# Scan exponents from one masked product, gMLP setup inside the attention stage, and sample keys turned by DMA

**Profiler page.** One profiled execution on the slowest core, in us unless ns is written; L12 is line 12 of the kernel. 1 busy time (PEld: TensorE's weight loads), 2 busy tenths in 40 slices (PEclk: granted clock), 3 DMA queues, 4 the chain that ended last, 5 costly groups with the idle time before them and its releaser, 6 DMA issues.

```text
span 970.6 us, 19288 instructions; the slowest of 8 cores (960.0 to 970.6 us)
## 1 busy us (share of the span) xinstructions
PE 885.5 (91%) x6856; PEld 481.6 (50%) x6856; DVE 578.4 (60%) x984; ACT 514.0 (53%) x882; POOL 161.9 (17%) x192
## 2 busy tenths in 40 slices
PE   2788998998999999999998899999988999998986
PEld 1334544556656555555554345555543555444433
DVE  3679995716766658989867772462452633333332
ACT  3566877456777567877772125555761322322210
POOL 2300001011002100000002232100330234233300
PEclk9989999899999999999999899999998999999999
DMA  9962104529302403030102039854899389999841
GB/s 213 207 85 88 55 2 44 74 30 181 48 2 33 67 2 45 1 45 2 23 23 45 22 55 128 118 82 67 119 167 216 98 199 238 220 214 234 209 141 54
DMA packets 101576, 94.54 MB, mean 97 GB/s; under 512 B 6114, under 2 KB 83714, under 8 KB 101484
## 3 DMA queue, kind: packets, MB, share of 16 engines
q0 software_dynamic: 54832, 43.10, 34.2%
q1 hardware_dynamic: 46652, 50.22, 17.2%
HBM read 116.16 MB, written 20.24 MB: 141 GB/s over the span
## 4 chain that ended last, share of the span: by engine, by line
PE 64%; DMA 16%; DVE 8%; issue 5%; ACT 4%; SPq 1%; POOL 0%; DVEq 0%; ACTq 0%; POOLq 0%
PE pp L747 22%; PE pp L911 11%; PE pp L1159 8%; DMA o_ssm_s<-ar 6%; PE pp L975 4%; DMA ring<-w_in 3%; DMA o_ssm_s<-mix 3%; DMA ar<-c_utri_s 2%; DMA o_mk<-mix 2%; PE pp L877 2%; PE pp L1067 1%; DVE ar L1301 1%; PE pp L923 1%; PE pp L939 1%; PE pp L853 1%
## 5 line engine op out<-in xcount | busy, mean ns | idle before, releaser
L747 PE MATMUL pp<-hn,ring 128*128 128x512 bf16 (+1 forms) x1120 | 230.2, 358 | 9.8 <-ACT hn L1846 4.2
L747 PEld LDWEIGHTS pp<-hn,ring 128*128 128x128 bf16 x1120 | 97.0, 99 | 113.7 <-issue 17.4
L911 PE MATMUL pp<-hn,ring 128*128 128x512 bf16 (+1 forms) x640 | 124.6, 342 | 4.3 <-DVE mix L1546 1.8
L1357 DVE SCALAR_TENSOR_TENSOR mix<-pp,ar,mix 128x509 f32<-128x509 f32 (+1 forms) x144 | 97.4, 738 | 19.6 <-ACT mix L1856 19.1
L1159 PE MATMUL pp<-hn,mix 128*128 128x512 bf16 (+1 forms) x420 | 96.2, 381 | 0.0
L1713 DVE TENSOR_TENSOR ar<-pp,ar 128x512 f32<-128x512 f32 (+1 forms) x34 | 23.2, 690 | 115.8 <-PE pp L1159 105.6
L577 POOL TENSOR_TENSOR ar<-ar 128x1 f32<-128x1 f32 (+1 forms) x53 | 37.5, 708 | 308.8 <-DVE ar L1720 137.1
L911 PEld LDWEIGHTS pp<-hn,ring 128*128 128x128 bf16 x640 | 53.3, 98 | 60.5 <-issue 8.5
L1159 PE MATMUL pp<-ring,mix 128*128 128x512 bf16 (+1 forms) x300 | 74.7, 399 | 3.6 <-DVE mix L1822 3.6
L1159 PEld LDWEIGHTS pp<-hn,mix 128*128 128x128 bf16 (+1 forms) x420 | 41.8, 99 | 50.3 <-issue 1.9
L975 PE MATMUL pp<-ring,hn 128*128 128x512 bf16 (+1 forms) x272 | 61.5, 383 | 0.0
(11 more groups left out here) (301 smaller groups left out, 1605.1 us busy)
## 6 DMA issues: line engine op xcount, KB each, us to landing
ring<-w_in POOLq DMA_DIRECT2D x27, 512.0 KB, 11.0
ar<-x_p SPq DMA_DIRECT2D x20, 512.0 KB, 8.5
ar<-ck POOLq DMA_DIRECT2D x16, 512.0 KB, 7.0
ar<-cv POOLq DMA_DIRECT2D x16, 512.0 KB, 9.2
y_p<-ar SPq DMA_DIRECT2D x16, 512.0 KB, 5.6
mix<-x_p SPq DMA_DIRECT2D x12, 512.0 KB, 7.3
ar<-st_ssm SPq DMA_DIRECT2D x22, 256.0 KB, 8.2
o_ssm_s<-ar SPq DMA_DIRECT2D x22, 256.0 KB, 8.3
```

Source lines behind the costliest of these rows:

```text
L747: ins = e.matmul(bank(b)[:, 0:n], w[:, k, (c % 2) * 128:(c % 2) * 128 + 128], hnT[:, k, lo:lo + n], start=k == 0, stop=k == 7)
L911: ins = e.matmul(bank(b)[:, 0:n], w[:, k, (c % 2) * 128:(c % 2) * 128 + 128], hnT[:, k, lo:lo + n], start=k == 0, stop=k == 7)
L1357: e.scalar_tensor_tensor(to, row[:, 0:509 + kk] if q == 0 else row[:, kk:kk + 509], cwc[:, c, 1 + kk:2 + kk], to, ALU.mult, ALU.add).then_ ...
```

**Timings so far.**

| what | value |
|---|---|
| time, median of 3 (lowest, highest) | 973.31 us (969.12, 974.84) |
| span of the profiled execution, slowest core | 970.6 us |
| TensorE busy | 885.5 us (91%) |
| VectorE busy | 578.4 us (60%) |
| ScalarE busy | 514.0 us (53%) |
| GpSimd busy | 161.9 us (17%) |
| DMA queue of GpSimd's issues, share of 16 engines | 34.2% (43.10 MB) |
| DMA queue of SyncE's issues, share of 16 engines | 17.2% (50.22 MB) |

**Reference program.**

```python
# scan, per chunk of 128 tokens; acum is the cumulative sum of dt * a in the chunk
decay = exp(where(l >= s, acum[l] - acum[s], -inf))
y_diag = einsum('ls,ls,sp->lp', C @ B.T, decay, x * dt)
y_off = einsum('ln,pn,l->lp', C, h, exp(acum))      # h: state before the chunk
h = h * exp(acum[-1]) + einsum('ln,l,lp->pn', B, exp(acum[-1] - acum), x * dt)
# sample attention, per sequence: 4 tokens against a cache of 256 keys x 4 heads x 256
s = einsum('thd,mhd->htm', q, cache_mem_k) * 256 ** -0.5
```

**Modification.**

- Exponents. One product per half chunk gives the whole exponent acum[l] - acum[s] + ln dt[s], with -1e30 where l < s. Its operands St and Mv hold constant mask rows and, in their upper rows, the three bf16 parts of acum and of ln dt - acum; these are written to DRAM once (acw) and fetched for every two steps by SyncE. The first product row (R), the lift (L), ScalarE's first exponential and VectorE's product with it (E) are gone.
- The carried part. C times the state is now one product (U), which VectorE scales by exp(acum), and four products with the identity add it to the output.
- The product x * dt * exp(...) for the state's increment moves from VectorE to GpSimd.
- Sample keys. GpSimd issues casts of the keys from DRAM to DRAM (ckb, bf16) from step 22 of the scan on; SyncE fetches them with transposing DMAs, two samples ahead. TensorE's transposes and ScalarE's copies of them are gone.
- The gMLP's setup (J) and all v rows stand in the lists of the scan stage; the buffers are laid out anew, and all four lists are in another order.

```diff
-        def exponent_rows(n):
...
-            for h in range(8):
-                ins = e.matmul(bank(b, 2)[:, h * 128:(h + 1) * 128], sel3[0:96, g * 8 + h:g * 8 + h + 1].to_broadcast([96, 128]), Tr[0:96, t0:t0 + 128], start=h % 4 == 0, stop=True, skip_group_check=True)
+        def exponents(n):
+            u, c = n // 2 % 2, n % 2
+            pe.wait_ge(*H.at("ops%d" % u, n // 2))
...
+            for half in range(2):
+                ins = e.matmul(bank(b + half), St[0:91, u, c, half * 128:(half + 1) * 128], Mv[0:91, u, c, half * 512:(half + 1) * 512], start=True, stop=True)
-        def lift(n):
...
-            for half in range(2):
-                o = R[:, half * 512:(half + 1) * 512]
-                e.matmul(o, Tr[0:96, t0:t0 + 128], sel3[0:96, 16 + g * 8 + half * 4:20 + g * 8 + half * 4].unsqueeze(2).to_broadcast([96, 4, 128]), start=False, stop=True, skip_group_check=True)
-                ins = e.matmul(o, ident_b[:, :], below[:, :].unsqueeze(1).to_broadcast([128, 4, 128]), start=False, stop=True, skip_group_check=True)
+        def carried(n):
+            b = take((7,), ("off", n), (D, ("ssd", n, "offs")))
+            pe.wait_ge(*A.at("ssd", n, "hTb"))
+            e.matmul(bank(b), bcT[:, 2 * g + 1, i * 128:(i + 1) * 128], hTb[n % 2][:, :], start=True, stop=True).then_inc(*P.mark("ssd", n, "off"))
         def out(n):
...
-            for c in range(4):
-                for part, of in ((xsbm[n % 2], Gd[n % 2]), (hTb[n % 2], eR[n % 2])):
-                    for h in (2 * c, 2 * c + 1):
...
+            if i > 0:
+                pe.wait_ge(*D.at("ssd", n, "offs"))
+                for c in range(4):
+                    e.matmul(y[:, c * 128:(c + 1) * 128], offs[n % 2][:, c * 128:(c + 1) * 128], ident_b[:, :], start=False, stop=True, skip_group_check=True)
+            for h in range(8):
+                c, hh = h // 2, h % 2
+                ins = e.matmul(y[hh * 64:(hh + 1) * 64, c * 128:(c + 1) * 128], xsbm[n % 2][:, h * 64:(h + 1) * 64], G2[:, :, h, :],
+                               start=False, stop=True, skip_group_check=True)
...
+        def exponent_operands(b):
+            g, u, t0 = b // 8, b % 2, (b % 8) * 256
+            if b >= 2:
+                sp.wait_ge(*P.at("ssd", 2 * b - 3, "R"))
...
+            for half in range(2):
+                e.dma_start(out=St[64:88, u, :, half * 128:(half + 1) * 128], in_=acw[48 + g * 24:72 + g * 24, t0:t0 + 256].rearrange("r (c s) -> r c s", c=2)).then_inc(*H.mark("ops%d" % u, b))
+            for c in range(2):
+                for half in range(2):
+                    l0 = t0 + c * 128 + half * 64
+                    e.dma_start(out=Mv[88:91, u, c, half * 512:(half + 1) * 512].rearrange("j (h l) -> j h l", h=8),
+                                in_=acw[g * 24:g * 24 + 24, l0:l0 + 64].rearrange("(j h) l -> j h l", j=3)).then_inc(*H.mark("ops%d" % u, b))
...
+            elif name == "c":
+                e.dma_start(out=ckb[at[0]], in_=ck[at[0]]).then_inc(*W.mark("keys", at[0]))
...
+        def turned_keys(s):
+            sp.wait_ge(*W.at("keys", s))
...
+            else:
+                sp.wait_ge(*P.at("sk", s - 2, "s"))
+            e.dma_start_transpose(out=kTs[s % 2], in_=ckb[s]).then_inc(*H.mark("kT%d" % (s % 2), s))
...
-        def sample_keys(s):
-            pe.wait_ge(*W.at("K%d" % (s % 2), s))
-            for hb in range(2):
...
-                        ins = e.transpose(bank_bf(b)[:, c * 256 + mt * 128:c * 256 + (mt + 1) * 128], Kb[s % 2][:, mt, (4 * hb + c) * 128:(4 * hb + c + 1) * 128], ident_b[:, :])
```

More of the change, by code:

```diff
@@ L150, in build @@
     cwc = alloc(12 * 8).rearrange("p (c k) -> p c k", c=12)
-    Tr = alloc(2048, BF16)
     tk_at = top[0]
     tk = [alloc(272) for i in range(4)]
-    below = alloc(128, BF16)
     s1, lnd, wgt, dec = [t.rearrange("p (i h) -> p i h", i=17) for t in tk]
     hT = alloc(1024); hTb = [alloc(512, BF16) for i in range(2)]
+    eac = alloc(256).rearrange("p (i h) -> p i h", i=16)
+    St = alloc(4 * 256, BF16).rearrange("p (u c x) -> p u c x", u=2, c=2)
+    Mv = alloc(4 * 1024, BF16).rearrange("p (u c x) -> p u c x", u=2, c=2)
     ssd0 = top[0]
-    Gd = [alloc(1024, BF16) for i in range(2)]; eR = [alloc(1024, BF16) for i in range(2)]
+    Gd = [alloc(1024, BF16) for i in range(2)]; offs = [alloc(512, BF16) for i in range(2)]
     xsbm = [alloc(640, BF16) for i in range(2)]; xdtE = [alloc(512, BF16) for i in range(2)]
     cbm = alloc(128, BF16)
+    top[0] = max(top[0], ssd0 + 12224)
     bc0 = top[0]
@@ L222, in build @@
     k_at = top[0]
-    wf, rh2 = alloc(1024), alloc(1024)
+    top[0] = k_at + 8192
+    assert top[0] >= bc0 + 8192
+    WT = alloc(1024, BF16).rearrange("p (h t) -> p h t", h=8)
+    BD = alloc(512, BF16).rearrange("p (h t) -> p h t", h=8)
+    w4 = alloc(512)
+    wraw, wf, nb2, rh2 = [mixf[:, 4224 + i * 1024:5248 + i * 1024] for i in range(4)]
     fin = [vg[3][:, 0:512], vg[3][:, 512:1024]]
@@ L228, in build @@
     tmp = [alloc(512) for i in range(2)]
-    Kb = [view(k_at + i * 4096, 2048, BF16).rearrange("p (m e) -> p m e", m=2) for i in range(2)]
-    kTs = alloc(2048, BF16).rearrange("p (c m) -> p c m", c=8)
+    kTs = [view(k_at + i * 4096, 2048, BF16).rearrange("p (c m) -> p c m", c=8) for i in range(2)]
     S_all = alloc(512).rearrange("p (m s) -> p m s", m=2)
@@ L339, in build @@
[L339 to L342, removed]
@@ L391, in build @@
+        c.8 c.9 pow.1.1 pow.1.2 c.10 w.25 c.11 pow.1.3 w.26 c.12 c.13 r.2 c.14 r.1 w.27 r.3 c.15 r.0 r.4 r.5 r.6 r.7 r.8 r.9 r.11 r.12 r.10 r.16 r.14 r.15
+        r.13
+        """)
+    SYNC_SCAN = pieces("""
+        A.2 kv.0 kv.1 kv.2 A.3 kv.3 A.4 kv.4 kv.5 kv.6 A.5 kv.7 A.6 A.7 A.8 A.9 A.10 A.11 A.12 A.13 A.14 A.15 ssm gmlp gm
+        """)
     LAST_USE = {}
     for name, *at in PE_SCAN:
+        if name == "v":
+            for n in range(2):
+                LAST_USE[("v", 2 * (at[0] % 2) + n)] = ("v", V_TILES[at[0] // 2], at[0] % 2)
+        if name == "z":
+            LAST_USE[("z", 3)] = ("proj", "z", 7, at[0])
@@ L400, in build @@
     MG_PIECES = [it[1:] for it in ACT_SCAN if it[0] == "mg"]
+    LAST_TILE = V_TILES[[it[1] for it in DVE_SCAN if it[0] == "LS"][-1]]
     LAST_GATE = [it[1:] for it in DVE_SCAN if it[0] == "mg"][-1]
@@ L475, in sync_program, with final_states @@
-        sp.wait_ge(*P.at("gsetup", "gmw", 1))
-        sp.wait_ge(*P.at("gsetup", "bias", 1))
-        for dst, src in ((gg[0:64, :], gm_norm_g.partition_broadcast(64)), (gb[0:64, :], gm_norm_b.partition_broadcast(64))):
-            e.dma_start(out=dst, in_=src).then_inc(*H.mark("gm"))
+        def final_states():
+            for g in range(2):
+                sp.wait_ge(*A.at("ssd", "final", g))
+                e.dma_start(out=o_ssm_p[4 * g:4 * g + 4].rearrange("a p n -> p a n"), in_=fin[g].rearrange("p (a n) -> p a n", a=4)).then_inc(*O.mark("ssm"))
@@ new lines, in spatial_weights @@
+        def spatial_weights():
+            sp.wait_ge(*P.at("ssd", "final", 1))
+            sp.wait_ge(*D.at("ssd", 31, "gated"))
+            for dst, src in ((wraw[:].rearrange("p (h s) -> p h s", h=8), gm_w.rearrange("h t s -> t h s")), (sel4[0:4, :], c_sel4), (same2[0:64, :], c_same_s),
+                             (nb2[0:1, :], gm_norm_b), (nb2[1:2, :].rearrange("p (j t) -> p j t", j=8), c_utri[0:1, :].unsqueeze(1).to_broadcast([1, 8, 128])),
+                             (rh2[1:2, :].rearrange("p (j t) -> p j t", j=8), gm_bs.unsqueeze(0))):
+                e.dma_start(out=dst, in_=src).then_inc(*H.mark("gmlp"))
@@ new lines, in norm_rows @@
+        def norm_rows():
+            sp.wait_ge(*P.at("ssd", "final", 1))
+            sp.wait_ge(*P.at("ynorm", 1, 3, "sums"))
+            for dst, src in ((gg[0:64, :], gm_norm_g.partition_broadcast(64)), (gb[0:64, :], gm_norm_b.partition_broadcast(64))):
+                e.dma_start(out=dst, in_=src).then_inc(*H.mark("gm"))
+        for name, *at in SYNC_SCAN:
+            if name == "A":
+                exponent_operands(*at)
+            elif name == "kv":
+                kind, n, mt = MEMORY_ROWS[at[0]]
+                sp.wait_ge(*A.at("mem", kind, n, mt))
+                e.dma_start(out=(o_mk if kind == "mk" else o_mv)[mt * 128:(mt + 1) * 128, n * 512:(n + 1) * 512], in_=kv_st[at[0] % 2]).then_inc(*O.mark("mem%d" % (at[0] % 2), at[0]))
+            elif name == "ssm":
+                final_states()
+            elif name == "gmlp":
+                spatial_weights()
+            elif name == "gm":
+                norm_rows()
@@ L479, in sync_program @@
+        def turned_keys(s):
+            sp.wait_ge(*W.at("keys", s))
+            if s < 2:
+                sp.wait_ge(*P.at("ssd", "final", 1))
+                sp.wait_ge(*P.at("ynorm", 1, 3, "sums"))
+                sp.wait_ge(*D.at("gates", *LAST_GATE))
+            else:
+                sp.wait_ge(*P.at("sk", s - 2, "s"))
+            e.dma_start_transpose(out=kTs[s % 2], in_=ckb[s]).then_inc(*H.mark("kT%d" % (s % 2), s))
+        for s in range(2):
```

(164 more changed lines are left out.)

317 lines of the change are left out of this document (119 added, 198 removed).

**Effect.** The kernel now needs 2.5% less time.

| | before | after |
|---|---|---|
| time, median of 4 (lowest, highest) | 971.21 us (967.94, 974.84) | 947.41 us (946.13, 949.00) |
| ratio (95% interval) | | 0.9754 (0.9722 to 0.9785) |
| profiled execution, slowest core | 970.6 us | 947.5 us |
| fastest core of that execution | 960.0 us | 916.5 us |
| TensorE busy | 885.5 us | 854.1 us |

What follows compares the result with a forecast made beforehand. TensorE was taken to set the time, busy 885.5 of 970.6 us. Gains of about 23, 14, 4 and 4 us make 45; with 6 us of costs, 973.3 - 45 + 6 = 934 us, range 916 to 960.

Steps and rivals of the forecast that it cites:

- TensorE's freed time in the scan: Chunked scan: TensorE's exponent, lifting and output products fall from 1.91 to 1.17 us a step, freeing about 23 us in 32.
- Lighter ScalarE and VectorE: Scan: ScalarE loses one of two exponentials a step, VectorE passes one product to GpSimd; 4 us less waiting.
- Key transposes: Sample attention: one sample's key transposes hold TensorE about 0.87 us net of overlap; removing sixteen gives 14 us.
- The gMLP setup beside the attention: Ahead of the gMLP setup: placing it beside the attention saves about 4 us of the wait for VectorE.
- 6 us for all new costs: Added for exponent operands through DRAM, early mask loads, new links in the state's chain and short waits at the last samples.
- short waits at the last samples: Last four samples come 4.4 us apart, less than a plain fetch's 7.0 us; the waits are within the 6 us.
- The way to a slower kernel: Transposing fetches serial on one queue, 17.4 us each against 9 between samples: about 112 us more, near 1045; chance of slower 0.09.

**Why the prediction was right, and which of its terms was mis-sized.**

The prediction was 934 us, with a range of 916 to 960 us. The kernel took 947.4 us, beside 971.2 us for the kernel before, ratio 0.9754 (0.9722 to 0.9785). The direction and the main sources of the gain were right; the costs were sized too small. That the time still fell well inside the range is in part because the range was wide.

- **Main cause.** The kernel is 24 us faster because the scan's exponents take less of TensorE and ScalarE together, and because TensorE no longer turns the sample keys; DMA traffic that came with the keys takes a good part of that back. With 0.77 us of TensorE products and the 1.03 us exponential put back into each scan step the kernel took 976.97 us, beside 976.49 us before: 24.8 us, as much as the whole gain. Without its own turning of the keys TensorE took 13.4 us less for the stage of the sample scores where it did not wait. Against that, the kernel was 10.9 us faster without 14 of the 16 casts of the keys to DRAM, and 11.3 us faster with plain fetches in place of the transposing ones (each with some 4 to 6 us of error). A kernel with the new exponents and the keys as before was not run, so whether the keys' part pays at all is open.
- **TensorE's freed time in the scan, 0.74 us a step or 23 us.** The rows after show 0.67 us, 21 us in all: adding the carried part takes 0.32 us where 0.22 was counted, the eight output products 0.35 where half of the sixteen's 0.57 was counted, and the four skip products ahead of them, which were not counted, 0.22 where they took 0.31. So the term was nearly right as busy time, but not as time of the kernel: with 0.77 us of products put back into each step, 24.6 us, the kernel gave back only 13.6 us.
- **Lighter ScalarE and VectorE, 4 us.** Too small. A second exponential alone, put back, costs 11.5 us. In the kernel before, first product, exponential, lifting product and exponential again stood in one chain a step; that this chain is the reason is argued and not shown. The two errors nearly cancel, which is luck: 27 us were foreseen for the exponents, and about 25 us came back. VectorE's load fell less than the change meant: two products of 45 us in all went away and one of 21 us came, but its busy time fell by only 12 us (578.4 to 566.5). Its product with the mask took 1.52 us where GpSimd's new one ran beside it, and 0.68 us where GpSimd was idle.
- **Key transposes, 14 us.** Right. From the first to the last score, which holds 15 of the 16, most cores of the kernel before needed 133.9 us, and a core that doesn't wait needs 120.5 us: 13.4 us.
- **The gMLP setup beside the attention, 4 us.** The wait for VectorE ahead of it (5.0 us) went away, and a wait of 2.2 to 9.7 us for the setup's own small loads came. Nothing of this term is left on most cores.
- **6 us for all new costs: the step that failed.** The casts of the keys to DRAM cost 10.9 us by the ratios to the kernel before on the same chip (0.9642 against the change's 0.9754): without 14 of the 16 the kernel took 940.61 us beside 976.49 us before, and the wait for the setup's loads fell from 2.2 to 9.7 us to at most 1.2 us. That traffic in a stretch with idle DMA engines was not counted at all. The fetches' turning cost 11.3 us: with plain fetches of the same bytes it took 937.93 us (ratio 0.9638), and with all but two fetches left out 938.72 us (0.9632), both beside 974.85 us before. Casts and turning were not left out together, so whether they add is not shown. The prediction did expect short waits at the last samples, but for a wrong reason. It had the last four samples 4.4 us apart, and the traces have them 8.2 to 8.6 us apart before and 7.3 to 7.8 us after where nothing waits. And the 7.0 us that it took for a plain fetch belong to a load that casts from f32; a plain fetch of the bf16 keys lands in 4.2 us at the median.
- **The way to a slower kernel: fetches of 17.4 us each, against 9 us between samples, would add 112 us.** That a transposing fetch is slower than a plain one was right (8.7 against 4.2 us at the median of core 7). The price of a slow one was not. A fetch goes out when the scores two samples before it are done, so it has some 16 us, and two can be under way at a time. On core 7 two fetches of 15.5 and 16.9 us cost TensorE 0.6 us together; only the last two, of 19.3 and 26.0 us beside the output weights' loads, cost 4.9 and 3.3 us. The Trainium skill, "DMA: Bandwidth & Descriptors", section "Latency and other measured facts", has 261 GB/s for a transposing DMA whose middle dimension isn't contiguous; from that a fetch of 0.52 MB would take 2.0 us, an estimate. The trace does not agree: on core 7 the best fetch landed in 4.8 us and the median one in 8.7 us, which is 60 GB/s, though a landing time holds more than the transfer (the best plain fetch took 3.2 us).
- **The metric.** The prediction added up one core's stream. The lost time differs by core (9.7 us for the setup's loads on one core and 2.2 on another, 8.8 us for keys on one and none on two), and the time is that of the slowest: in the profiled execution the median core took 933 us, and the slowest 947.5.

The balance, from the start of the scan stage: up to the first score the median core gains 20 us (583.3 to 563.3), of which the exponents bring about 26 (589.7 us with the products and the exponential put back, 563.3 without) and the casts take 10 (553.4 us without them); the 4 us that are left over are the rest of the new order, or error. The score stage gains 13.4 us without waits and 1.2 us on the slowest core. What the new wait for the memory rows' stores (2.8 to 7.6 us by core) and VectorE's slower products beside GpSimd cost was not run.

**What to carry to other kernels.**

When work is moved off the busy engine onto DMAs, the new transfers have to be priced against the small loads that stand beside them, not against the average DMA share: a stretch of idle DMA engines had one set of setup loads on the critical path, and the casts delayed just those. Fetch transposed data well ahead, and not where large weight loads run. When a product moves from VectorE to GpSimd, look at what VectorE does in the same moment: here its own product took more than twice as long. And a metric of the slowest core needs every new wait counted at its worst core, with the clock that TensorE loses behind it.

**What the runs showed of the hardware.**

- A transposing DMA of 0.52 MB held SyncE's queue for 2.0 to 13.9 us (median 4.5) on core 7 and for 1.6 to 13.8 us (median 2.7) on core 0, and a plain one of the same bytes for 0.32 us. While the last ones ran beside weight loads, the DMA engines were full at 143 GB/s, and at 225 GB/s right after.
- With 24.6 us of TensorE products put back the kernel gave back 13.6 us, with 33 us of ScalarE exponentials 11.5 us, and with both 24.8 us: alone, about half of the first and two thirds of the second were hidden, and together they cost their sum.
- Behind a wait TensorE's clock was lower. On core 7 the granted clock was 1.00 up to 680 us and 0.50 (1.2 GHz) from 685 to 690 us, behind an idle time of 4.88 us. At the gMLP's setup a f32 transpose of 128 x 128 took 421 ns behind waits of 5.5 and 9.7 us (cores 7 and 5), and 272 ns behind one of 2.2 us (core 0).
- VectorE's product with the mask, 128 x 1024 bf16 elements in SBUF, took 673 to 693 ns in all 57 executions with no GpSimd instruction beside them. It took 1.52 us where it started 0.07 us behind GpSimd's bf16 product of 128 x 512, which took its usual 1.04 us. VectorE's product that reads its input from PSUM (the carried part) took 692 ns at the median beside GpSimd's product and 683 ns without it. This is read from the trace; no run changed it alone. The weighting moved to GpSimd takes 1095 ns there at the mean of core 7, and took 685 ns on VectorE.
